# First latent tile's rows times step sizes: on ScalarE per head, in place of GpSimd

**Profiler page.** The page is one execution under the profiler, slowest core; times in us unless marked ns, Lnnn a source line. Parts: engine busy times, 40 slices in busy tenths (PEclk is TensorE's granted clock), DMA queues, the critical chain, the costliest instruction groups (busy, mean ns, idle before and its releaser), DMA issues.

```text
span 2120.2 us, 27657 instructions
## 1 busy us (share of the span) xinstructions
PE 2051.2 (97%) x10136; PEld 1640.0 (77%) x10136; DVE 1572.4 (74%) x1528; ACT 1107.4 (52%) x1143; POOL 111.4 (5%) x77
## 2 busy tenths in 40 slices
PE   7999999999999899989899999999999999999997
PEld 5766788888888778857747888888888888888886
DVE  3675577666665766669637888788888879888898
ACT  4463422222222533422216777776877777787775
POOL 0001000000004110025200000000000000000100
PEclk9999999999999999999999999999999999999999
DMA  9362354344542123412056999999999999999994
GB/s 344 118 235 86 119 195 163 137 156 142 178 138 80 60 80 92 147 60 80 31 179 231 376 351 375 345 381 374 351 375 352 373 347 379 359 367 377 353 394 194
DMA packets 238187, 501.96 MB, mean 237 GB/s; under 512 B 10584, under 2 KB 51976, under 8 KB 238120
## 3 DMA queue, kind: packets, MB, share of 16 engines
q1 hardware_dynamic: 231976, 490.46, 64.2%
q0 software_dynamic: 1904, 5.89, 0.7%
q10 hardware_dynamic: 4240, 4.70, 0.6%
HBM read 494.71 MB, written 6.31 MB: 236 GB/s over the span
## 4 chain that ended last, share of the span: by engine, by line
PE 84%; DVE 9%; ACT 3%; issue 3%; DMA 1%; SPq 0%; ACTq 0%; DVEq 0%
PE PS L2491 13%; PE PS L2495 13%; PE PS L2494 13%; PE PS L2056 12%; PE PS L2058 11%; PE PS L2057 11%; PE PS L2438 3%; PE PS L1995 2%; DVE m_lo L1771 1%; PE PS L2535 1%; PE PS L2159 1%; ACT H L1091 1%; DMA w_raw<-in_attn_w_qkv 1%; PE PS L2375 1%; PE PS L2008 1%
## 5 line engine op out<-in xcount | busy, mean ns | idle before, releaser
L1771 DVE TENSOR_TENSOR m_lo<-m_raw,m_hi 128x2048 fp32r<-128x2048 f32 x336 | 751.5, 2288 | 143.8 <-ACT m_hi L1075 142.9
L1075 ACT ACTIVATE m_hi<-m_raw 128x2048 fp32r<-128x2048 f32 x336 | 621.5, 1908 | 66.6 <-DMA m_raw<-in_moe_w_gate 42.4
L2491 PE MATMUL PS<-m_hi,xe_hi 128*128 128x512 f32 x896 | 351.0, 392 | 9.2 <-DVE m_lo L1771 5.9
L2495 PE MATMUL PS<-m_hi,xe_lo 128*128 128x512 f32 x896 | 349.6, 390 | 0.0
L2494 PE MATMUL PS<-m_lo,xe_hi 128*128 128x512 f32 x896 | 349.1, 390 | 0.0
L2491 PEld LDWEIGHTS PS<-m_hi,xe_hi 128*128 128x128 f32 x896 | 168.6, 188 | 47.9 <-DVE m_lo L1771 9.9
L2495 PEld LDWEIGHTS PS<-m_hi,xe_lo 128*128 128x128 f32 x896 | 168.4, 188 | 35.4
L2494 PEld LDWEIGHTS PS<-m_lo,xe_hi 128*128 128x128 f32 x896 | 168.7, 188 | 34.5
L2491 PE MATMUL PS<-m_hi,hT_hi 128*128 128x512 f32 x448 | 179.2, 400 | 0.0
L2056 PE MATMUL PS<-a_hi,f_hi 128*128 128x512 f32 x448 | 175.3, 391 | 2.5 <-DVE a_lo L1423 2.5
L2495 PE MATMUL PS<-m_hi,hT_lo 128*128 128x512 f32 x448 | 174.9, 390 | 0.0
(11 more groups left out here) (357 smaller groups left out, 3208.7 us busy)
## 6 DMA issues: line engine op xcount, KB each, us to landing
m_raw<-in_moe_w_gate SPq DMA_DIRECT2D x112, 1024.0 KB, 5.2
m_raw<-in_moe_w_up SPq DMA_DIRECT2D x112, 1024.0 KB, 5.4
m_raw<-in_moe_w_down SPq DMA_DIRECT2D x112, 1024.0 KB, 5.0
slab<-in_w_mod SPq DMA_DIRECT2D x19, 2048.0 KB, 9.8
s_raw<-in_ssd_w_in SPq DMA_DIRECT2D x20, 1024.0 KB, 5.3
f_raw<-in_ffn_w_gate SPq DMA_DIRECT2D x14, 1024.0 KB, 5.0
f_raw<-in_ffn_w_up SPq DMA_DIRECT2D x14, 1024.0 KB, 5.1
f_raw<-in_ffn_w_down SPq DMA_DIRECT2D x14, 1024.0 KB, 4.9
```

Source lines behind the costliest of these rows:

```text
L1075: nc.scalar.activation(m_hi[:, v % HS_, :], m_raw[:, v % RS, :], ACT.Copy).then_inc(moe_hi, 1)
L1771: nc.vector.tensor_tensor(m_lo[:, v % RS, :], m_raw[:, v % RS, :], m_hi[:, v % HS_, :].bitcast(F32), ALU.subtract)\
L2491: ins = nc.tensor.matmul(bank, hi, w_hi, start=start, stop=False)
L2495: return nc.tensor.matmul(bank, lo, w_hi, start=False, stop=stop)
```

**Timings so far.**

| | us |
|---|---|
| time, median of 3 runs (2121.94 to 2122.72) | 2122.2 |
| time of the profiled execution | 2122.42 |
| its span | 2120.2 |
| TensorE matmul busy, whole span | 2051.2 (97%) |
| VectorE busy, whole span | 1572.4 (74%) |
| ScalarE busy, whole span | 1107.4 (52%) |
| GpSimd busy, whole span | 111.4 (5%) |

**Reference program.**

```python
def _ssd_scan(xh, dt, A, Bm, Cm, h0):
    ...
    cb = jnp.einsum('bclgn,bcsgn->bclsg', C_, B_)
    y_diag = jnp.einsum('bclsg,bclsgr,bcsgrp->bclgrp', cb, decay, x_ * dt_[..., None])
    ...
    w_state = jnp.exp(last - dA_cs) * dt_
    states = jnp.einsum('bclgn,bclgr,bclgrp->bcgrpn', B_, w_state, x_)
    ...
    y_off = jnp.einsum('bclgn,bcgrpn,bclgr->bclgrp', C_, h_in, jnp.exp(dA_cs))
    return (y_diag + y_off).reshape(xh.shape), h_final
```

**Patch.** ScalarE makes the first tile's products head by head, as 64 copies of 128x64 with a scale by row, behind its copies of the states. GpSimd makes only the second tile's two. Those who read `xdt` wait for both engines.

```diff
@@ gpsimd
                 if r == 2:
-                    for i in range(2 * LT):
-
-                        if i == 0:
-                            pool.wait_ge(xw_ready, 4)
-                        if i == 2:
-                            pool.wait_ge(v_full, v0["st2"] + 2 * SG)
-                        pool.tensor_tensor(heads(xdt[i // 2][:, i % 2, :]), heads(xt[:, CT + i // 2, :]),
-                                           by_head(dt_[:, CT + i // 2, SH * (i % 2):SH * (i % 2) + SH]), ALU.mult)\
-                            .then_inc(xdt_ready, 1)
+                    pool.wait_ge(v_full, v0["st2"] + 2 * SG)
+                    for d_ in range(2):
+                        pool.tensor_tensor(heads(xdt[1][:, d_, :]), heads(xt[:, CT + 1, :]),
+                                           by_head(dt_[:, CT + 1, SH * d_:SH * d_ + SH]), ALU.mult).then_inc(xdt_ready, 1)
@@ scalar, behind the copies of the states
+            act.wait_ge(xw_ready, 4)
+            for d in range(2):
+                for h in range(SH):
+                    c_ = slice(h * HDIM, h * HDIM + HDIM)
+                    nc.scalar.activation(xdt[0][:, d, c_], xt[:, CT, c_], ACT.Copy, scale=dt_[:, CT, SH * d + h:SH * d + h + 1])\
+                        .then_inc(xdt0_ready, 1)
@@ vector, ahead of the loop of eight steps (TensorE has the same two waits)
-            dve.wait_ge(xdt_ready, 2 * LT)
+            dve.wait_ge(xdt0_ready, 2 * SH)
+            dve.wait_ge(xdt_ready, 2)
```

More of the change, by code:

```diff
@@ L292, in backbone @@
         sp_in, sp_exp, alog_ready, da_ready = (sem(n) for n in ("sp_in", "sp_exp", "alog_ready", "da_ready"))
-        xdt_ready = sem("xdt_ready")
+        xdt_ready, xdt0_ready = sem("xdt_ready"), sem("xdt0_ready")
         xw_ready, xw_used, ld_ready, states_used, m_ready = (sem(n) for n in ("xw_ready", "xw_used", "ld_ready", "states_used", "m_ready"))
@@ L2405, in _ @@
             segments(0)
-            pe.wait_ge(xdt_ready, 2 * LT)
+            pe.wait_ge(xdt0_ready, 2 * SH)
+            pe.wait_ge(xdt_ready, 2)
             for it in range(LT * SG):
```

**Effect.** Run time stayed within half a per cent, down by 0.23%.

The changed kernel takes 2117.3 us, the median of ten runs (2113.5 to 2119.4). The kernel before took 2122.1 us in the ten runs beside them (2120.8 to 2123.7). The ratio is 0.9977 with a 95% interval of 0.9968 to 0.9987: faster by 4.8 us, with 2.8 to 6.8 us inside the interval. The profiled execution after took 2117.87 us and has a span of 2115.9 us, against 2122.42 and 2120.2 before.

What follows compares the result with a forecast made beforehand. The prediction took VectorE to set the pace where the change acts, in the chain weigh(4), weigh(5), carried state, off-diagonal products. Removing GpSimd's stall gave 2122.2 - 4.7 = 2117.5 us, range 2115.6 to 2120.2, with ScalarE's added work off the path.

Steps and rivals of the forecast that it cites:

- The two engines take turns by whole operations: At weigh(4) and weigh(5): whichever of VectorE and GpSimd comes second stands until the other's operation ends; the pair took 10.33 us.
- The sum, 4.7 us: At the scan's last weigh product: weigh(5) waits for TensorE's products of weigh(3), ending near 935.7 instead of 940.4.
- The second tile's products meet VectorE much as before, 0 to 1 us: Behind weigh(5)'s matmuls: the second tile's products stay on GpSimd, with a change of 0 to 1 us counted.
- ScalarE's 64 operations cost 0.30 to 0.35 us each with the gap, and end near 955: Before ScalarE's first exponential: 19 to 23 us added from 934.1, off the path, some 8 us clear.
- The gain lasts to the end: Behind the scan: semaphores release everything in turn, expert weights' loads too, so the 4.7 us should last to the end.

**Why the prediction was right.**

The main cause of the measured 4.8 us: GpSimd's two whole 128x2048 products no longer hold up two VectorE products that lie on the chain of the scan, the last two of six in which VectorE weighs the rows for the state products. From the start of the third weigh product to the end of the last one the kernel before took 17.20 us and the kernel after 12.59, with TensorE's granted clock at 1.00 in both: 4.61 us. With the first tile's products left out of every engine's program the same stretch took 12.59 us and the kernel 2118.5 us (ratio 0.9978, against 0.9977 for the change), so ScalarE's share of the change costs no time that could be measured, with intervals that reach 2 us to either side.

I forecast 2117.5 us, in 2115.6 to 2120.2, with faster as the likeliest; 2117.3 us was measured. That forecast and median lie 0.2 us apart is in part luck: the interval of the gain is 4 us wide, and some of the steps below were off by more than 0.2 us and made up for each other. Step by step:

- **The two engines take turns by whole operations.** Right. In the kernel before, the last two weigh products were shown as 4.70 and 5.70 us, where such a product takes 2.29 us alone, and each ended some 2.15 us after the GpSimd product that it stood for. With GpSimd's products kept in place but cut into eight pieces each, of 612 ns, the weigh products took 2.29 and 2.62 us and the kernel 2119.1 us (ratio 0.9981), most of the gain without ScalarE. In the Trainium skill, "SBUF — State Buffer", section "Who interferes with whom", a VectorE instruction with two SBUF inputs contends with a GpSimd instruction that reads SBUF for a shared pair of ports, which is an exclusive lock, and a VectorE instruction with at most one SBUF input does not contend outside its 2-port modes. The traces agree with both halves: with all of GpSimd's products moved behind the last state product (2120.5 us), VectorE's operations with one input in PSUM kept 0.69 us beside them, and the additions with both inputs in SBUF took up to 2.67 us in place of 0.69.
- **The sum, 4.7 us: the last weigh product ends at 935.7 in place of 940.4, since it must still wait for TensorE to multiply the rows weighed two products before.** Right: 4.61 us by the stretches. That bound is what made the term smaller than the 10.33 - 4.58 = 5.75 us by which the pair was stretched, and it reads in the kernel after as the 1.14 us of idle time before the last weigh product.
- **The second tile's products meet VectorE much as before, 0 to 1 us.** The size held by luck, the step did not. The stretch from the last weigh product to the loop became 0.81 us shorter, but the collision itself did not stay: the addition that had taken 2.67 us beside GpSimd took 0.93 in the kernel after, 1.74 us less. Against that VectorE stood 2.19 and 0.61 us for TensorE, where it had stood 1.24 and 0.17, 1.39 us more. There TensorE's granted clock was 0.88 and 0.78 in the 5 us stretches from 940 and 945, so it lay at its lower level (1.2 GHz of 2.4) for part of them. Some 0.4 us came back just ahead of these waits, where VectorE in the kernel before had waited for a TensorE at a granted clock of 0.66. The collision is a matter of phase: the second tile's two GpSimd products held one addition to 4.01 us in the kernel with the first tile's products left out (2118.5 us), and to 2.31 us in one where ScalarE made one direction of the first tile and GpSimd the other (2119.0 us).
- **ScalarE's 64 operations cost 0.30 to 0.35 us each with the gap, and end near 955.** Mis-sized on the safe side. Each has a duration of 336 ns but they follow one another every 15.37 / 64 = 0.240 us, so they end at 948.5. The prediction had added a gap where they overlap. By the figures of the Trainium skill, "ScalarE: Activation LUTs", section "What ACT_TABLE_LOAD costs", an operation with one pointer operand takes 186 + 93 + 0.833 x 64 = 332 ns, an estimate, and neighbours overlap by about 93 ns, which leaves 239 ns. The trace agrees with both, at 336 and 240 ns. The exponential's table load of 1.28 us moved behind them and was hidden too, and ScalarE still stood 12.12 us.
- **The gain lasts to the end.** In the medians it does: 4.8 us. In the profiled pair it held only in part: the loop began 5.42 us earlier, counted from the third weigh product, and the first expert load only 3.73 us earlier. Of the 1.69 us lost between, 1.45 stand in the loop's first diagonal matmuls, 7.00 us in place of 5.55, with a granted clock of 0.61 and 0.50 in the two 5 us stretches from 970 in the kernel after. The prediction had no term for this. The profiled execution of the kernel after was also 0.84 us ahead where the third weigh product starts, before anything that was changed. Whether the change itself brings the loss in the loop stays open. From the loop's start to the first expert load the six profiled executions took 101.7 us at a mean granted clock of 0.93 (the first tile's products left out), 101.8 and 102.2 at 0.92 (the kernel before, one direction on ScalarE), 102.5 at 0.92 (all products late) and 103.2 and 103.5 at 0.90 (the pieces, the changed kernel): in these six it goes with the clock, and not with whether ScalarE made the products.

**What to carry to other kernels.**

When two engines take turns at a resource, look for the operation of the critical engine that is longer than its own kind elsewhere in the trace (10.33 us for two of 2.29) and ask which engine was mid-operation at its start. The price is then set by the length of the other engine's single operation and by the slack of the chain, not by the total amount of work: one product of 3.62 us in the way cost 1.2 us here, two cost 4.6, and the same work in sixteen pieces of 0.61 us cost 0.33 us up to the same point and some 0.6 us behind it. So there are two cures: moving the work to an idle engine that doesn't take turns with the critical one, as ScalarE here (its operations kept to 332 to 338 ns beside VectorE's products, and these to 2.29 us), or cutting it into short operations. Moving it only later on the same engine kept half the gain by the medians, as it met other operations of the same kind.

**What the runs showed of the hardware that was not expected.**

- Cutting a GpSimd product of 128x2048 into eight of 128x256 raises its cost. Whole products that nothing holds start 3.58 us apart, and such pieces 0.57 us apart (928.23, 928.80 and 929.37), so eight pieces take about 4.6 us. About 0.14 us of each small operation then doesn't go with its size, if the rest does.
- The same turn-taking is left at the loop's start in the kernel before and the changed one, where GpSimd makes `ld`: the last addition ahead of the loop took 2.16 and 2.17 us in place of 0.69, and the first masked product 2.80 us before, where the shortest of its kind took 1.22. What that costs was not tested.
- TensorE's lower clock level (1.2 GHz of 2.4) falls at other places of the scan, though TensorE's work is the same: a 5 us stretch with a granted clock of 0.50 starts at 980 in the kernel before and at 975 in the kernel after, and none lies from 970 to 990 with the first tile's products left out. The changed kernel's runs spread over 5.8 us and those of the kernel in pieces over 9.7 us, more than the gain. In these two kernels the spread goes with the mean granted clock, from 2113.5 us at 0.989 to 2119.4 at 0.986 in the changed kernel and from 2114.4 at 0.992 to 2124.1 at 0.985 in the one in pieces. No run changed the clock alone, so that it is the cause is not shown.
